# First loads reordered: half a weight tile first on SyncE, the first tile of x on ScalarE's queue

### What does this kernel compute?

```python
def reference(x, g_mix, w_in, ...):           # x: 1 x 1024 x 1024, float32
    h = rms_norm(x, g_mix)                    # x * rsqrt(mean(x*x) + EPS) * g
    proj = h @ w_in                           # q, k, v of 8 + 8 heads, forget and gate logits
    ...
    v_sb = split_heads(proj[..., OFF_SB + 2 * SB_WIDTH:OFF_FOX], N_SB_HEADS)
    ...                                       # attention A (stick-breaking), B (forgetting)
    x = x + mixed @ w_out
    h = rms_norm(x, g_ffn)
    u = causal_depthwise_conv(h @ w_up, conv_w, conv_b)
    return x + (silu(gate) * val) @ w_down
```

### What does the change do?

SyncE loads the columns (`cols`) and the first half of weight tile 0, waits until that half has landed, and then loads the second half, x1, x2, w1 and x3; the constants and masks come after these and no longer after x1. The first tile of x is loaded from ScalarE's DMA queue, ahead of its table load. ScalarE and VectorE split the two halves of weight tile 0 apart from each other. TensorE begins with x-high times w-high, then x-high times w-low, then x-low times w-high (before, the second and third were the other way round), and runs 16 warm-up matmuls, not 20.

```diff
--- before.py
+++ after.py
@@ -41,7 +41,7 @@
 PAIRS = H // 2
 W = 1024
 RAWS, LATE_RAWS, RING = 6, 2, 3
-WARM = 20
+WARM = 16
 SB, FX = 0, 1
 UNITS = 2 * (H + 1)
 SB_HALO, FX_HALO = H, 2 * H + 1
@@ -91,6 +91,7 @@
 ITEMS += [("w", w) for w in range(4, NW)]
 ITEM_OF_W = {n: i for i, (kind, n) in enumerate(ITEMS) if kind == "w"}
 ITEM_OF_X = {n: i for i, (kind, n) in enumerate(ITEMS) if kind == "x"}
+FIRST_X, FIRST_W = ITEM_OF_X[0], ITEM_OF_W[0]
 
 
 def whole(w):
@@ -241,6 +242,7 @@
 
         raw_in = [sem(f"raw_in{j}") for j in range(RAWS + LATE_RAWS)]
         w_high, low_v, low_g, w_used = sem("w_high"), sem("low_v"), sem("low_g"), sem("w_used")
+        first_w_in, first_w_high, first_w_low = sem("first_w_in"), sem("first_w_high"), sem("first_w_low")
         cols_sem, mats_sem, masks_sem, pad_sem = sem("cols_in"), sem("mats_in"), sem("masks_in"), sem("pad_in")
         ones_set, eps_set, gq_set = sem("ones_set"), sem("eps_set"), sem("gq_set")
         const_r, wf_high, wf_low = sem("const_r"), sem("wf_high"), sem("wf_low")
@@ -344,14 +346,18 @@
                     sp.wait_ge(w_used, WIDX["out", 0] if RAW[i] == RAWS else WIDX["up", 0, 0])
                 kind, n = ITEMS[i]
                 sp.dma_start(raw[RAW[i]], xt[n] if kind == "x" else wall[n]).then_inc(raw_in[RAW[i]], 16)
+            first = raw[RAW[FIRST_W]]
             sp.dma_start(cols[:], cols_in).then_inc(cols_sem, 16)
-            for i in range(3):
+            sp.dma_start(first[:, 0:HALF], wall[0][:, 0:HALF]).then_inc(first_w_in, 16)
+            sp.wait_ge(first_w_in, 16)
+            sp.dma_start(first[:, HALF:W], wall[0][:, HALF:W]).then_inc(raw_in[RAW[FIRST_W]], 16)
+            for i in range(FIRST_W + 1, RAWS):
                 load(i)
             sp.dma_start(mats[:], mats_in[:, 0:2, :]).then_inc(mats_sem, 16)
             sp.dma_start(stage_t[:, 0:2 * P].rearrange("p (a b) -> p a b", a=2), mats_in[:, 2:4, :]).then_inc(masks_sem, 16)
             sp.dma_start(hmask[:], hmask_in).then_inc(masks_sem, 16)
             sp.dma_start(o_t[0:H, 0:S], pad_in).then_inc(pad_sem, 16)
-            for i in range(3, len(ITEMS)):
+            for i in range(RAWS, len(ITEMS)):
                 if i == ITEM_OF_W[WIDX["k", 2]]:
 
                     sp.wait_ge(f_dve, 3)
@@ -600,14 +606,15 @@
             pe.wait_ge(ones_set, 1)
             for n in range(WARM):
                 pe.matmul(pv[:, 0:P], ones[:], ones[:], start=True, stop=True)
-            pe.wait_ge(w_high, 2)
+            pe.wait_ge(first_w_high, 1)
+            pe.wait_ge(w_high, 1)
             for part in range(3):
                 if part == 1:
-                    pe.wait_ge(*low_done(ITEM_OF_X[0]))
+                    pe.wait_ge(first_w_low, 1)
                 elif part == 2:
-                    split_ready(pe, 0)
+                    pe.wait_ge(*low_done(FIRST_X))
                 for t in range(6):
-                    pe.matmul(v_bank[t], xhl[:, 0, part % 2, t * P:(t + 1) * P], parts(0)[part // 2][:, 0:HALF], start=part == 0, stop=False)
+                    pe.matmul(v_bank[t], xhl[:, 0, part // 2, t * P:(t + 1) * P], parts(0)[part % 2][:, 0:HALF], start=part == 0, stop=False)
             for kt in range(1, KT):
                 pe.wait_ge(*low_done(ITEM_OF_X[kt]))
                 split_ready(pe, kt // 2)
@@ -869,6 +876,7 @@
                     act.wait_ge(raw_in[RAW[i]], 16 * RAW_FILLS[i])
                     kind, w = ITEMS[i]
                     t = raw[RAW[i]]
+                    part = slice(HALF if i == FIRST_W else 0, W)
                     if kind == "x":
                         act.activation(xhl[:, w, 0, :], t, ACT.Copy, scale=cols[:, CG_MIX + w:CG_MIX + w + 1]).then_inc(w_high, 1)
                     else:
@@ -877,7 +885,7 @@
                             act.wait_ge(w_used, PREV[w] + 1)
                         elif slot_of(w)[0] == "x":
                             act.wait_ge(w_used, WIDX["branch", 0])
-                        act.activation(parts(w)[0], t, ACT.Copy).then_inc(w_high, 1)
+                        act.activation(parts(w)[0][:, part], t[:, part], ACT.Copy).then_inc(w_high, 1)
                     if i and ITEMS[i - 1][0] == "x":
                         square(i - 1)
                 high_at[0] = max(high_at[0], n)
@@ -1038,7 +1046,10 @@
                 act.activation(otmp_h[0:HD, :, :], pvh[HD:P, :, 0, :], ACT.Copy)
                 act.activation(otmp_h[HD:P, :, :], pvh[0:HD, :, 1, :], ACT.Copy).then_inc(h_half, 1)
 
+            act.dma_start(raw[RAW[FIRST_X]], xt[0]).then_inc(raw_in[RAW[FIRST_X]], 16)
             act.preload_act_table_set("natural_log_exp_and_others")
+            act.wait_ge(first_w_in, 16)
+            act.activation(parts(0)[0][:, 0:HALF], raw[RAW[FIRST_W]][:, 0:HALF], ACT.Copy).then_inc(first_w_high, 1)
             act.wait_ge(cols_sem, 16)
             act.wait_ge(eps_set, 1)
             high_to(2)
@@ -1251,13 +1262,14 @@
                         continue
                     kind, w = ITEMS[i]
                     t = raw[RAW[i]]
+                    part = slice(HALF if i == FIRST_W else 0, W)
                     dve.wait_ge(w_high, HIGH_COUNT[i])
                     if kind == "x":
                         dve.scalar_tensor_tensor(out=xhl[:, w, 1, :], in0=t, scalar=cols[:, CG_MIX + w:CG_MIX + w + 1],
                                                  in1=xhl[:, w, 0, :].bitcast(F32), op0=ALU.mult, op1=ALU.subtract).then_inc(low_v, 1)
                     else:
                         hi, lo = parts(w)
-                        dve.tensor_tensor(lo, t, hi.bitcast(F32), ALU.subtract).then_inc(low_v, 1)
+                        dve.tensor_tensor(lo[:, part], t[:, part], hi[:, part].bitcast(F32), ALU.subtract).then_inc(low_v, 1)
                 low_at[0] = max(low_at[0], n)
 
             def low_through(*key):
@@ -1412,6 +1424,9 @@
                 dve.tensor_tensor(gates[m], pjb[GATE_BANK[m]][:, 0:T], rown[:], ALU.mult).then_inc(g_scaled, 1)
 
             dve.memset(eps, EPS).then_inc(eps_set, 1)
+            dve.wait_ge(first_w_high, 1)
+            hi, lo = parts(0)
+            dve.tensor_tensor(lo[:, 0:HALF], raw[RAW[FIRST_W]][:, 0:HALF], hi[:, 0:HALF].bitcast(F32), ALU.subtract).then_inc(first_w_low, 1)
             dve.wait_ge(cols_sem, 16)
             dve.tensor_scalar(gqs, cols[:, C_GQ:C_GQ + 1], HD ** -0.5, None, ALU.mult).then_inc(gq_set, 1)
             low_to(2)
```

### Where does the old version spend its time?

One profiled execution on the slowest core, in us unless ns is written; L12 is line 12 of the kernel. 1 busy time (PEld: TensorE's weight loads), 2 busy tenths in 40 slices (PEclk: granted clock), 3 DMA queues, 4 the chain that ended last, 5 costly groups with the idle time before them and its releaser, 6 DMA issues.

```text
span 476.6 us, 7647 instructions; the slowest of 8 cores (469.2 to 476.6 us)
## 1 busy us (share of the span) xinstructions
PE 459.3 (96%) x2998; PEld 403.8 (85%) x2998; DVE 278.1 (58%) x500; ACT 241.3 (51%) x410; POOL 33.1 (7%) x34
## 2 busy tenths in 40 slices
PE   7999999999999999999999999989899999999995
PEld 6788778878888897999887868888899999999993
DVE  2591345898797977341454646553323676667674
ACT  4781246688778958241444535435034454444452
POOL 1000001120220520020020200000000000000000
PEclk9999999999999999999999999989999999999998
DMA  7872011260202121121053442832899999999961
GB/s 211 261 254 107 1 52 38 64 238 11 88 1 88 53 81 46 45 89 44 1 163 103 133 133 82 212 108 92 263 341 336 306 336 316 297 333 299 329 248 44
DMA packets 21763, 74.45 MB, mean 156 GB/s; under 512 B 2352, under 2 KB 3776, under 8 KB 21728
## 3 DMA queue, kind: packets, MB, share of 16 engines
q1 hardware_dynamic: 20400, 69.45, 44.2%
q10 hardware_dynamic: 1328, 4.52, 3.4%
HBM read 73.40 MB, written 0.56 MB: 155 GB/s over the span
## 4 chain that ended last, share of the span: by engine, by line
PE 66%; DVE 17%; DMA 9%; ACT 4%; issue 2%; SPq 1%; ACTq 0%; DVEq 0%
PE scores L410 13%; PE project L410 12%; PE turn_and_values L828 5%; DMA cum<-neg_cum_forget 4%; DVE prob L1322 3%; PE project L449 3%; PE project L448 3%; PE project L447 3%; PE project L415 3%; PE project L417 3%; PE project L416 3%; PE turn_and_values L535 3%; DMA raw<-in_wall 2%; DVE prob_turned L1358 2%; DVE prob L1328 2%
## 5 line engine op out<-in xcount | busy, mean ns | idle before, releaser
L447 PE MATMUL project<-x_split,ring_h 128*128 128x512 f32 x112 | 44.5, 397 | 0.0
L449 PE MATMUL project<-x_split,ring_l 128*128 128x512 f32 x112 | 43.9, 392 | 0.0
L448 PE MATMUL project<-x_split,ring_h 128*128 128x512 f32 x112 | 43.8, 391 | 0.0
L410 PE MATMUL project<-own_x_scaled,raw 128*128 128x130 f32 x336 | 41.8, 282 | 0.0
L410 PEld LDWEIGHTS project<-own_x_scaled,raw 128*128 128x128 f32 x336 | 40.8, 197 | 0.4
L410 PEld LDWEIGHTS scores<-token_scale,raw 128*128 128x128 f32 x336 | 39.2, 190 | 0.7
L410 PE MATMUL scores<-token_scale,raw 128*128 128x130 f32 x336 | 39.7, 274 | 0.0
L396 POOL TENSOR_TENSOR ring_l<-raw,ring_h 128x1024 fp32r<-128x1024 f32 x10 | 28.2, 2828 | 127.3 <-ACT ring_h L880 127.3
L1209 ACT ACTIVATE prob<-stage,cols 128x128 f32<-128x128 f32 x44 | 19.3, 486 | 29.3 <-DVE stage L1612 29.3
L415 PE MATMUL project<-ring_h,x_split 128*128 128x256 f32 (+1 forms) x112 | 33.5, 299 | 0.1
L417 PE MATMUL project<-ring_h,x_split 128*128 128x256 f32 (+1 forms) x112 | 33.0, 294 | 0.0
(11 more groups left out here) (252 smaller groups left out, 1030.2 us busy)
## 6 DMA issues: line engine op xcount, KB each, us to landing
raw<-in_wall SPq DMA_DIRECT2D x105, 512.0 KB, 5.8
attn_out<-in_wall SPq DMA_DIRECT2D x9, 512.0 KB, 6.2
raw<-in_xt SPq DMA_DIRECT2D x8, 512.0 KB, 6.7
cum<-neg_cum_forget ACTq DMA_DIRECT2D x8, 512.0 KB, 4.4
cum<-in_wall SPq DMA_DIRECT2D x8, 512.0 KB, 5.5
prob<-in_xt SPq DMA_DIRECT2D x1, 520.0 KB, 9.3
out<-attn_out ACTq DMA_DIRECT2D x1, 256.0 KB, 2.1
out<-attn_out SPq DMA_DIRECT2D x1, 256.0 KB, 2.0
```

Of the source, the lines that this page charges most:

```text
L410: mm = pe.matmul(o[:, 0:T], raw[RAW[i]][:, kt * P:(kt + 1) * P], moving[:, kt, :], start=kt == first, stop=kt == last)
L447: pe.matmul(pjb[c], hi[:, kt, :], xh, start=kt == 0, stop=False)
L448: pe.matmul(pjb[c], hi[:, kt, :], xl, start=False, stop=False)
L449: mm = pe.matmul(pjb[c], lo[:, kt, :], xh, start=False, stop=kt == KT - 1)
```

### How fast was the old version?

| | us |
|---|---|
| time, median of 3 (lowest to highest) | 478.98 (478.2 to 482.24) |
| time of the profiled execution | 478.4 |
| its span, slowest core (all cores) | 476.6 (469.2 to 476.6) |
| TensorE matmul busy | 459.3 (96%) |
| VectorE busy | 278.1 (58%) |
| ScalarE busy | 241.3 (51%) |
| mean granted TensorE clock of the slowest core | 0.992 |

### What was expected?

The prediction took first loads and their processing as the bound, then TensorE after about 23 us. With the matmul at 23.14 us 1 to 2 us earlier, 478.98 less 1.6 gave 477.4 us, range 475.6 to 479.3.

### Faster or slower?

New time over old: 0.9958, so close to no change.

| | before | after |
|---|---|---|
| time, median of 12 runs (us) | 479.59 | 477.44 |
| ratio after / before, 95% interval | | 0.9958 (0.9939 to 0.9978) |
| span of the profiled execution, slowest core | 476.6 | 476.2 |
| first real matmul, mean of the 8 cores | 9.6 | 8.5 |
| landing of the first tile of x, mean of the cores | 6.6 | 6.0 |

The kernel is 0.42% faster, about 2 us. But the start, up to the column sums (the 16 matmuls behind the first projection, L622 before and L629 after), is 1.7 us *later* in the mean of the cores. Disturbed runs, in which cores of a die show a granted clock of about 0.8 to 0.95, are left out of the ratios; two profiles of experiments have such a pair of cores, and those two cores are left out where it is said.

The account below looks back on a forecast made before the run.

Parts of the forecast that it names:

- x lands near 5.8 us, half a weight tile is split before it, and the first matmul comes some 3 us earlier: Kernel start: x on its own queue, half-tile split (about 0.55 us) before x arrives; first matmul near 7 us, from 10.01.
- Most of this is not on the path; the chain runs through the third tile of x: Start: most of the 3 us doesn't set the end; waits run through x's third tile to the matmul at 23.14 us.
- 304 KB of constants no longer go ahead of the third tile of x: about 1 us: SyncE's early loads: without constants and masks ahead, that tile gains about 1 us at 276 to 337 GB/s.
- SyncE issues nothing while half a tile lands, the third tile of x is still issued near 5.5 us, and the bubble is small: SyncE's wait at the start: issue time of that tile stays near 5.5 us; a small bubble takes back some gain.
- the start 1 to 2 us earlier: End of the chain in the start: the matmul at 23.14 us was expected 1 to 2 us earlier.
- The way to the other side that the prediction named: SyncE's wait: DMA engines run dry 2 us or more, x's third tile lands after 13.87; time about 480.5 us.
- The shift lasts to the end: After 23.14 us: TensorE waits for little (1.5 us for a weight load), so the earlier start carries through: 1.6 us.

### Why the time was forecast well and the way to it was not

The time, 477.44 us against 477.4 foretold, was met, and its direction. The explanation failed in most of its steps, so the number was met by luck, by errors that cancelled.

**"x lands near 5.8 us, half a weight tile is split before it, and the first matmul comes some 3 us earlier."** The first part held: x landed at 6.0 us in the mean of the cores (6.6 before). The second failed: the half tile landed at 6.7 us, behind x on every core, and ScalarE, which splits it first, came to x only at 7.2 us (6.7 before). Columns, half a weight tile and x were in flight together. The first matmul came 1.1 us earlier (8.5 for 9.6) and not 3.

**"Most of this is not on the path; the chain runs through the third tile of x."** Wrong. Before the change TensorE stood still for at most 0.5 us on any core between its first matmul and the column sums, and only 0.06 us ahead of the matmul at 23.14 us at which that chain ends. The first matmul set the start. A chain of releases was read as a chain of waits.

**"304 KB of constants no longer go ahead of the third tile of x: about 1 us."** The tile did come earlier with that part alone, by 0.6 us (12.6 for 13.2 us). It didn't move the start of the column sums (43.7 for 43.6), since TensorE wasn't waiting there.

**"SyncE issues nothing while half a tile lands, the third tile of x is still issued near 5.5 us, and the bubble is small."** This is the step that failed worst. The half tile landed at 5.6 to 7.4 us, only then was the next load issued, the third tile of x at 6.5 to 8.2, and the DMA engines of the slowest core moved 122 GB/s between 5 and 10 us (276 before). The third tile of x was split 1.1 us later (14.3 for 13.2; 14.7 in a second trace), and not earlier, and the column sums started at 45.3 and 46.1 us in two traces, 43.6 before, where the forecast had the start 1 to 2 us earlier. With the wait taken out the engines moved 281 GB/s and the column sums started at 43.9. The gap opened a wait of up to 4.1 us in TensorE (2.3 in the mean), behind which the granted clock fell to 0.60 in the stretch from 18 to 22 us. The way to the other side that the prediction named, DMA engines that run dry, is what happened; only its price, a slower kernel, did not come.

**"The shift lasts to the end."** For 136.0 us behind the column sums it does, within 0.1 us on every core. Then it doesn't: the attention stage takes 117 to 123 us by core, and is no fixed length of matmuls.

**The main cause of the measured gain**, as far as one was found, is that TensorE waits less for the loads of the forget bias. Each head of the forgetting attention needs such a load, of 512 KB. In the kernel before, the slowest of the eight took 7.4 us in the mean of the cores, TensorE waited 1.1 us in the attention stage for the work behind them, and the stage took 119.2 us; after the change these were 6.9 and 6.7 us, 0.4 and 0.2 us, and 118.1 and 117.7 us. The loads are slower when the two cores of a pair (0 and 1, 2 and 3, ...) come to them at the same time: pairs under 1 us apart had a stage of 120.5 us, pairs over 4 us apart one of 117.8, a correlation of -0.74 for these pairs and of -0.19 to -0.48 for three other pairings.

Three experiments bear on it. With all cores' starts put together (44.4 to 45.4 us) by more warm-up in the kernel before, the stage rose to 119.3 to 121.4 us, the slowest load to 8.2 and TensorE's wait to 2.0. With these loads cut to an eighth of their rows (the right bias of seven heads is left out), both kernels had a stage of 116.6 to 117.1 us on all cores at full clock, the kernel before became faster by a ratio of 0.9921 (0.9888 to 0.9954), and the change then showed no gain on top (0.9946, 0.9912 to 0.9979). And with SyncE's wait taken out of the change, its gain was gone (1.0015, 0.9982 to 1.0048). The change does pull the pairs apart: 3.0 to 4.4 and 3.4 to 6.2 us in its two traces, 0.1 to 4.5 before. A wait for one's own load can split a pair, since the core that lands first also issues first (first half tiles of cores 0 and 1 at 5.6 and 6.8 us, their column sums at 42.3 and 45.3). With the wait taken out the pairs were 0.8 to 3.1 us apart, 2.0 in the mean for 3.8 and 5.1; but with the wait kept and the constants back behind x1 they were no further apart than that, so this is likely and not shown.

The Trainium skill, HBM Reference, in its opening lines, says that the memory is shared between pairs of NeuronCores; by that rule, the traces agree: the distance that counts is the one to the neighbour. The Trainium skill, DMA: Bandwidth & Descriptors, section "Latency and other measured facts", gives 0.2 us for an access to that memory in the mean and 2 us at high load. No run here shows a single access; the loads of this case, 3.3 us at the least and 8.7 at the most for the same 512 KB, spread by more than these 1.8 us.

**What stays open.** The sum of the traces isn't the sum of the times: in the mean of the cores the two traces of the change gain 0.1 and 0.5 us of span, the timed runs about 2 us on the slowest core. On one chip, over 12 runs of the change and 23 of the kernel before, the mean core's span fell by 0.9 us (472.7 for 473.6) and the slowest core's by 1.4 (476.6 for 478.0), so part of the gain is that the slowest core is less far from the mean. Between the last score and the end 0.7 and 1.4 us were gained, as much as in the attention stage itself: in the first trace 0.4 us of it is clock and the rest shorter waits of TensorE, in the second most is shorter waits, and why these fell no run shows. The change with the constants back behind x1 took a ratio of 1.0018 (0.9996 to 1.0039); it makes TensorE wait 0.9 us for weight tile 1, and its pairs are only 1.5 to 2.8 us apart, but its start is no later and its stage (118.4 us) hardly longer than with the change. Nor is the pairs' distance all of it: the change with 25 warm-up matmuls kept its pairs apart (2.1 to 5.6 us, stage 118.1) and was no faster than before (0.9998, 0.9968 to 1.0027). The distances count from each core's own first instruction, and no trace shows that neighbours begin together. That a later start costs time is shown: with the constants ahead of the second half tile too, the column sums started at 48.1 us and the kernel took a ratio of 1.0051 (1.0022 to 1.0081). That its gain comes from the loads of the bias is shown for the attention stage; for the whole time the two kernels with narrow loads speak for it, with four and nine runs that count. That it is the distance in the pair which makes these loads fast rests on the correlation and on the kernel with all starts together.

### What carries over to other kernels?

In a program on all cores, read the start of every core and not of the slowest alone: a change in the first microseconds also changes how far neighbours are apart, and with it loads hundreds of microseconds later. A chain view names what released each step, not how long it was waited for: read it beside the waits of the engine that you want to move. A wait of the issuing engine at the start leaves the DMA engines idle (here the start was 1.4 to 2.2 us earlier without it); whether the whole time gains by taking it out has to be measured, and here it didn't. When a forecast time is met, check its steps in the trace before believing them; here the number held and the start moved the other way.

### What did the hardware show that I had not expected?

- The same load, of the same size and from the same line, took 3.5 to 8.7 us within one core's stage (core 2 of the kernel before with 36 warm-up matmuls). Cut to an eighth of its rows it took 2.0 to 5.9 over all cores of both kernels.
- Half a weight tile, 256 KB at the head of SyncE's queue behind 137.5 KB of columns, took 4.5 to 6.2 us from issue to landing while x came in on the other queue. The 137.5 KB of columns took 2.0 to 3.0 us before and 3.8 to 5.5 us after, by core, with the same issue at 0.74 us. On a queue of its own, and issued 0.4 us earlier, x landed 0.6 us earlier in the mean (6.0 for 6.6).
- A wait of TensorE in the start doesn't cost clock by its length alone. It was lost behind a single wait of 4.0 us ahead of the first matmul (core 7 before) and behind one of 4.1 us in mid-projection (core 7 after), but also on a core with waits of 2.0 and 2.3 us (core 5 after), and kept on one with 2.1 and 2.9 us (core 1 after). The row of 18 to 22 us (0.60) and the one of 22 to 26 us behind it (1.00), with TensorE busy in both, show the clock coming back under work. The Trainium skill, TensorE: Matmul & The Clock Gate, Part 1, says that the throttled state is the default and activity releases it; these rows agree.
